# Softmax sums applied to the result of a pair of heads, and attention steps in groups of two units

### What is the reference?

```python
h = rms_norm(x, g_attn);  z = h @ w_in          # q, k, v of both branches, indexer, gates
# branch a: causal softmax attention (with 512 tokens all past blocks are chosen)
# branch b: causal softmax attention over the top-128 keys of an indexer
probs = jax.nn.softmax(logits, axis=-1)
o = einsum('...k,...kd->...d', probs, v)
merged = sigmoid(ga) * (o_a @ w_br_a) + sigmoid(gb) * (o_b @ w_br_b)
x = x + merged @ w_out
x = x + hier_moe(rms_norm(x, g_ffn), ...)       # 32 experts, top 2
x = x + sigmoid(rms_norm(x, g_ple) @ w_ple_gate) * (p @ w_ple_proj)
return rms_norm(x, g_final)
```

### What does the change do?

The probabilities stay unscaled. The inverted row sums of a unit are spread by GpSimd to 64 columns per head; after the fourth unit of a pair TensorE transposes the four tiles of spread sums (turn_s, bank 5), ScalarE copies them to SBUF and VectorE multiplies the pair's result by them; GpSimd then makes the high and low parts. The steps of attention come in groups of two units: scores of u and u+1, turn_p of u-3, pv of u-5 and u-4, turn_p of u-2. The transposes of q and k of the second branch stay between the last steps of the first. One semaphore of the tail is merged into another.

```diff
@@ -101,19 +101,17 @@
 
 def attention_steps(branch, between=()):
 
-    out, between = [], list(between)
-    for u in range(LAG, NU + LAG + 1):
-        if u < NU:
-            out.append(("scores", branch, u))
-        if u < NU + LAG:
-            out.append(("turn_p", branch, u - LAG))
-        if u > LAG:
-            out.append(("pv", branch, u - LAG - 1))
-        if u >= NU - 1:
-            out += between[:2]
-            between = between[2:]
-    assert not between
-    return out
+    step = lambda kind, *units: [(kind, branch, u) for u in units]
+    pairs = [list(between[n:n + 2]) for n in range(0, 8, 2)]
+    out = []
+    for u in range(LAG, NU, 2):
+        out += step("scores", *range(u, min(u + 2, NU))) + step("turn_p", u - LAG)
+        out += step("pv", *[v for v in (u - LAG - 2, u - LAG - 1) if v >= 0]) + step("turn_p", u - LAG + 1)
+        if u > LAG + 2 and (u - LAG) % NT == 0:
+            out += step("turn_s", (u - LAG) // NT - 1)
+    out += pairs[0] + step("pv", NU - 4) + step("turn_p", NU - 2) + pairs[1] + step("pv", NU - 3)
+    out += step("turn_p", NU - 1) + pairs[2] + step("pv", NU - 2) + pairs[3] + step("pv", NU - 1)
+    return out + step("turn_s", NH // 2 - 1)
 
 def front_steps():
 
@@ -220,7 +218,7 @@
              3: [("turn", "ix", 0)]}
 
 BESIDE_GATE = {0: [("turn_p", "b", NU - 2), ("pv", "b", NU - 3)], 1: [("turn_p", "b", NU - 1), ("pv", "b", NU - 2)],
-               2: [("pv", "b", NU - 1)], 3: []}
+               2: [("pv", "b", NU - 1), ("turn_s", "b", NH // 2 - 1)], 3: []}
 
 VB = [HALF_OF["z", "vb", i] for i in range(2)]
 
@@ -357,6 +355,7 @@
     kt_ = sb("kt", "qk", [P, NT, S], skip=8 * K)[:]
     v_sb = sb("v", "v", [P, NT, AW])[:]
     rope_t = sb("rope_t", "rope", [P, NT, NH, 2 * ROT])
+    sums_wide = sb("sums_wide", "rope", [P, 2, NT, P])
     work = sb("work", "work", [P, 9 * P])
     iqt = sb("iqt", "o", [P, NT, S], skip=8 * K)[:]
     ikt = sb("ikt", "ik", [P, S])
@@ -369,6 +368,7 @@
     ot_at = {"a": "o", "b": "stage"}
     ot_hi = {x_: sb(f"ot_{x_}_hi", ot_at[x_], [P, NT, S], F32R)[:] for x_ in "ab"}
     ot_lo = {x_: sb(f"ot_{x_}_lo", ot_at[x_], [P, NT, S], F32R, skip=8 * K)[:] for x_ in "ab"}
+    ot_sum = {x_: sb(f"ot_{x_}_sum", ot_at[x_], [P, NT, S], skip=8 * K)[:] for x_ in "ab"}
     merged = sb("merged", "qk", [P, KD, S])[:]
     inv_row = sb("inv_row", "work", [P, S])[:]
     inv_wide = sb("inv_wide", "work", [P, NT, P], skip=2 * K)[:]
@@ -590,6 +591,12 @@
             eng.wait_ge(sem_, value)
 
     BR = {"a": 0, "b": 1}
+
+    def exps_to(u, h):
+
+        if LAG <= u % NU < NU - 1:
+            return 2 * u + 2 * h + u % 2
+        return 2 * u + h + 1
 
     def turned_banks(eng, u, wait):
 
@@ -895,6 +902,8 @@
                 if (a, i) == ("qa", 0):
                     half_product(s, (act_hi, act_lo), 4 * i, beside_qa)
                     return
+                if (a, i) == ("vb", 0):
+                    drained(pe, ("ot", "a", NH // 2 - 1))
                 if a != "ix":
                     half_product(s, (act_hi, act_lo), 4 * i, (lambda t: beside_z(s, t)) if s in BESIDE_Z else None)
                     return
@@ -942,13 +951,23 @@
                 turned_banks(pe, s, claim)
                 if t == 2:
                     drained(pe, ("turn_p", a, i - 2, 1))
+                    if i > NT:
+                        drained(pe, ("ot", a, i // NT - 1))
                 for h in range(2):
-                    pe.wait_ge(p_scaled, 2 * u + h + 1)
+                    pe.wait_ge(exp_done, exps_to(u, h))
                     for j in range(t + 1):
                         at = (h * (t + 1) + j) * P
                         mm = pe.transpose(bank[4 + at // S][:, at % S:at % S + P], prob[u % len(prob)][:, h, j * P:(j + 1) * P], ident)
                     if h or t == NT - 1:
                         mm.then_inc(bank_filled[BANK[s + (h if t == NT - 1 else 0,)][0]], 1)
+            elif kind == "turn_s":
+                n = NH // 2 * BR[a] + i
+                pe.wait_ge(sums_spread, NT * (n + 1))
+                if i < NH // 2 - 1:
+                    drained(pe, ("turn_p", a, NT * (i + 1), 1))
+                for t in range(NT):
+                    mm = pe.transpose(bank[5][:, t * P:(t + 1) * P], sums_wide[:, n % 2, t, :], ident)
+                mm.then_inc(sums_turned, 1)
             elif kind == "pv":
                 (pair, t), u = unit(i), NU * BR[a] + i
                 if i == 0:
@@ -977,8 +996,8 @@
             elif kind in ("branch_a", "branch_b"):
                 x_ = kind[-1]
                 if a == 0:
-                    for pair in range(NH // 2):
-                        drained(pe, ("ot", x_, pair))
+                    pe.wait_ge(ot_low, NH // 2 * (BR[x_] + 1))
+                    drained(pe, ("ot", "b", NH // 2 - 1))
                 half_product_turned(s, (ot_hi[x_], ot_lo[x_]), 0)
             elif kind == "out":
                 if a == 0:
@@ -1327,6 +1346,8 @@
 
             u, w = NU * BR[s[1]] + s[2], (unit(s[2])[1] + 1) * P
             n = u % len(prob)
+            if u >= len(prob):
+                act.wait_ge(sums_spread, u - len(prob) + 1)
             drained(act, s + (h,))
             act.activation(prob[n][:, h, 0:w], prob[n][:, h, 0:w], ACT.Exp, bias=nm[:, n, h:h + 1], scale=-1.0,
                            accum_out=rs[:, n, h:h + 1]).then_inc(exp_done, 1)
@@ -1401,10 +1422,9 @@
                     act.copy(prob_t[u % len(prob_t)][:, 0:w], ps[:, 0:w]).then_inc(bank_drained[BANK[s + (0,)][0]], 1)
                 if i + LAG < NU:
                     exponent(("scores", a, i + LAG), 1)
-            elif kind == "pv":
-                if i % NT == NT - 1:
-                    pair = unit(i)[0]
-                    act.copy(ot_hi[a][:, pair, :], filled(act, ("ot", a, pair))).then_inc(turn_hi, 1)
+            elif kind == "turn_s":
+                act.wait_ge(sums_turned, 2 * (NH // 2 * BR[a] + i) + 1)
+                act.copy(ot_sum[a][:, i, :], bank[5]).then_inc(sums_turned, 1)
         act.dma_start(g_in[:], g_attn[0].rearrange("(k p) -> p k", p=P), allow_slow_non_contiguous=True).then_inc(gain_in, 16)
         act.wait_ge(eps_set, 1)
         act.activation(spare[:], eps[:, 0:1], ACT.Copy, scale=eps[:, 0:1])
@@ -1573,7 +1593,7 @@
 
         def tail_roots(t):
             act.wait_ge(tail_squared, t + 2)
-            act.activation(stat[:, 4 + t:6 + t], stat[:, t:t + 2], ACT.Sqrt, scale=1.0 / D, bias=eps[:, 0:1]).then_inc(tail_rms, 1)
+            act.activation(stat[:, 4 + t:6 + t], stat[:, t:t + 2], ACT.Sqrt, scale=1.0 / D, bias=eps[:, 0:1]).then_inc(rooted, 1)
 
         gate_split_high(0)
         gate_split_high(1)
@@ -1704,7 +1724,10 @@
                     dve.tensor_tensor_reduce(out=prob[n][:, h, 0:w], in0=ps[:, 0:w], in1=bias, scale=-HD ** -0.5,
                                              scalar=3.0e38, op0=ALU.add, op1=ALU.min, accum_out=nm[:, n, h:h + 1]
                                              ).then_inc(bank_drained[BANK[s + (h,)][0]], 1)
-                if i:
+                if 0 < i <= LAG:
+                    invert_sums(a, i - 1)
+                elif i > LAG and i % 2:
+                    invert_sums(a, i - 2)
                     invert_sums(a, i - 1)
             elif kind == "turn_p":
                 t, u = unit(i)[1], NU * BR[a] + i
@@ -1718,13 +1741,10 @@
                     filled(dve, s + (0,))
                     dve.tensor_copy(dst[:, 0:6 * P], psum[:, 4:6, :].rearrange("p b s -> p (b s)")[:, 0:6 * P]
                                     ).then_inc(bank_drained[BANK[s + (0,)][0]], 1)
-            elif kind == "pv":
-                if i % NT == NT - 1:
-                    ot = ("ot", a, unit(i)[0])
-                    n_turned[0] += 1
-                    dve.wait_ge(turn_hi, n_turned[0])
-                    dve.tensor_tensor(ot_lo[a][:, ot[2], :], bank[BANK[ot][0]], ot_hi[a][:, ot[2], :].bitcast(F32), ALU.subtract
-                                      ).then_inc(bank_drained[BANK[ot][0]], 1)
+            elif kind == "turn_s":
+                dve.wait_ge(sums_turned, 2 * (NH // 2 * BR[a] + i) + 2)
+                low = ot_sum[a][:, i, :]
+                dve.tensor_tensor(low, filled(dve, ("ot", a, i)), low, ALU.mult).then_inc(bank_drained[BANK["ot", a, i][0]], 1)
             elif kind in ("branch_a", "branch_b"):
                 gate = "gate_" + kind[-1]
                 for t in range(NT):
@@ -1785,7 +1805,7 @@
         def invert_sums(branch, i):
 
             u = NU * BR[branch] + i
-            dve.wait_ge(exp_done, 2 * u + 2)
+            dve.wait_ge(exp_done, exps_to(u, 1))
             dve.reciprocal(rs[:, u % len(prob)], rs[:, u % len(prob)]).then_inc(sum_inverted, 1)
 
         def topk_round(r):
@@ -2141,7 +2161,7 @@
             dve.wait_ge(tail_squared, t + 2)
             ms, sq, v, y, a = (stat[:, 4 * k + t:4 * k + t + 2] for k in range(5))
             half_mean(ms, v)
-            dve.wait_ge(tail_rms, t // 2 + 1)
```

(36 more changed lines are left out.)

### What does the profiler show before the change?

One profiled execution on the slowest core, in us unless ns is written; L12 is line 12 of the kernel. 1 busy time (PEld: TensorE's weight loads), 2 busy tenths in 40 slices (PEclk: granted clock), 3 DMA queues, 4 the chain that ended last, 5 costly groups with the idle time before them and its releaser, 6 DMA issues.

```text
span 996.7 us, 12099 instructions
## 1 busy us (share of the span) xinstructions
PE 967.7 (97%) x4818; PEld 593.6 (60%) x4818; DVE 380.4 (38%) x785; ACT 305.9 (31%) x536; POOL 134.7 (14%) x137
## 2 busy tenths in 40 slices
PE   8999999999999999999999999999998998999996
PEld 6776887676788888886434444444443443443475
DVE  4344896655353536327211111110111111013776
ACT  6445335746433214242111111111111111211555
POOL 0320234926500000000000100000000000001000
PEclk9999999999999999999999999999999999999998
DMA  9512230000082350856999999999999999999902
GB/s 333 183 49 79 85 92 2 2 1 2 1 296 85 94 195 7 350 201 249 414 391 423 419 421 421 422 421 420 421 420 420 421 420 422 415 421 405 369 1 85
DMA packets 59145, 256.05 MB, mean 257 GB/s; under 512 B 12222, under 2 KB 12862, under 8 KB 34000
## 3 DMA queue, kind: packets, MB, share of 16 engines
q1 hardware_dynamic: 50224, 248.26, 62.4%
q0 software_dynamic: 2560, 4.20, 1.1%
q10 hardware_dynamic: 6304, 2.80, 1.1%
HBM read 248.95 MB, written 10.49 MB: 260 GB/s over the span
## 4 chain that ended last, share of the span: by engine, by line
PE 81%; DMA 12%; DVE 2%; POOL 2%; ACT 2%; issue 0%; DVEq 0%; SPq 0%
PE psum L749 37%; PE psum L1119 17%; DMA slot<-in_w_up 12%; PE psum L1075 5%; PE psum L1139 4%; PE psum L1140 4%; PE psum L1095 1%; PE psum L1159 1%; PE psum L1261 1%; PE psum L1085 1%; PE psum L964 1%; PE psum L949 1%; PE psum L937 1%; POOL raw L2211 1%; PE psum L737 1%; PE psum L925 1%
## 5 line engine op out<-in xcount | busy, mean ns | idle before, releaser
L1119 PE MATMUL psum<-slot,xt 128*64 128x512 f32 x512 | 232.7, 598 | 10.1 <-DMA slot<-in_w_up 9.4
L1120 PE MATMUL psum<-slot,xt 128*64 128x512 f32 x512 | 232.9, 598 | 0.0
L1119 PEld LDWEIGHTS psum<-slot,xt 128*64 128x64 f32 x512 | 65.8, 137 | 131.9 <-issue 127.7
L1139 PE MATMUL psum<-slot,ht 128*64 128x512 f32 x256 | 115.9, 595 | 0.0
L1140 PE MATMUL psum<-slot,ht 128*64 128x512 f32 x256 | 115.9, 596 | 0.0
L749 PE MATMUL psum<-w_hi,act_hi 128*128 128x512 f32 x288 | 114.8, 399 | 0.3 <-DVE act_lo L1655 0.3
L2227 POOL DMA_INDIRECT pair_rows<-y,slot_pair x30 | 30.3, 1012 | 618.3 <-ACT y L1500 618.3
L749 PE MATMUL psum<-w_lo,act_hi 128*128 128x512 f32 x288 | 112.5, 391 | 0.0
L749 PE MATMUL psum<-w_hi,act_lo 128*128 128x512 f32 x288 | 112.3, 390 | 0.0
L574 DVE TENSOR_TENSOR w_lo<-raw,w_hi 128x2048 fp32r<-128x2048 f32 (+1 forms) x30 | 69.3, 2308 | 90.3 <-ACT w_hi L569 90.2
L1493 ACT ACTIVATE small<-psum,slot_inv 64x512 f32<-64x512 f32 x32 | 21.9, 684 | 250.3 <-PE psum L1120 249.3
(11 more groups left out here) (294 smaller groups left out, 1490.1 us busy)
## 6 DMA issues: line engine op xcount, KB each, us to landing
slot<-in_w_gate SPq DMA_DIRECT2D x64, 1024.0 KB, 21.2
slot<-in_w_up SPq DMA_DIRECT2D x64, 1024.0 KB, 20.7
slot<-in_w_down SPq DMA_DIRECT2D x64, 1024.0 KB, 22.0
raw<-in_w_in SPq DMA_DIRECT2D x21, 1024.0 KB, 5.1
raw<-in_w_out SPq DMA_DIRECT2D x4, 1024.0 KB, 5.7
pair_in<-pair_rows SPq DMA_DIRECT2D x4, 1024.0 KB, 14.8
slot<-in_w_ple_gate SPq DMA_DIRECT2D x4, 1024.0 KB, 12.3
rows_tok<-in_x SPq DMA_DIRECT2D x8, 256.0 KB, 5.2
```

The source lines that it names most:

```text
L1119: mm_g = pe.matmul(ps[FIRST:2 * FIRST, :], left, g[:, k, :], start=first, stop=last)
L1120: mm_u = pe.matmul(ps[0:FIRST, :], left, u[:, k, :], start=first, stop=last)
L1139: pe.matmul(ps[0:FIRST, :], left, w[:, k, 0:512], start=first, stop=last)
```

### What were the times without the change?

| what | value |
|---|---|
| time, median of 3 runs | 998.81 us (998.16 to 998.91) |
| span of the profiled execution | 996.7 us |
| TensorE busy | 967.7 us (97%) |
| VectorE busy | 380.4 us (38%) |
| ScalarE busy | 305.9 us (31%) |
| GpSimd busy | 134.7 us (14%) |
| chain that ended last: TensorE, DMA | 81%, 12% |
| DMA packets | 256.05 MB, mean 257 GB/s |

### Did it help?

Change in run time: +0.6%.

The changed kernel takes 1005.03 us (median of 4 runs, 1004.34 to 1005.63) against 998.86 us (998.16 to 1000.2) for the kernel before on the same chip: a ratio of 1.006, 95% interval 1.0042 to 1.0077. It is slower by about 6 us, as forecast in direction; the forecast was 1001.5 us with a range to 1004.5 us, so the loss is more than twice what was forecast and lies outside the range.

What follows compares the result with a forecast made beforehand. TensorE was taken to bound the kernel during attention, so delays arrive whole. Per branch -2.2 - 1.5 + 1.7 + 2.2 + 1.2 = +1.4 us, with 1.3 us once +4.1 us, taken as +2.7 us: 1001.5 us, range 997.0 to 1004.5.

Steps and rivals of the forecast that it cites:

- transposes of sums: Attention on TensorE: sixteen added transposes of the spread row sums per branch cost 1.7 us per branch.
- fewer changes of kind: TensorE in attention: grouping two units saves about 13 changes of 0.16 us per branch, 2.2 us per branch.
- old idle gone: TensorE in attention: with GpSimd's scaling off the path, at most 1.47 us of idle per branch goes.
- four waits behind the transposes of sums: Twice per branch, TensorE waits for ScalarE's copy and VectorE's multiply: 0.65 us, plus 0.45 us at the next bank.
- two waits at the start of each branch: First two probability transposes, side by side on one bank behind two exponentials: 1.2 us per branch.
- wait ahead of the v product of branch b: Second branch's v product starts only after the first's last sums are copied and multiplied: 1.3 us, once.
- taken: Whole kernel: the net slowdown finally forecast, +2.7 us, after lowering the summed +4.1 us for overlap.
- the discount: Attention: some old idle and new waits were said to overlap other work, so +4.1 us became +2.7 us.
- the saving: TensorE in attention: the gain from about 13 fewer changes of kind per branch, 2.2 us per branch.
- The way to the other side: Attention: ScalarE and VectorE keep up, new waits near zero, old ones gone: -2.7 us, 996.1 us; faster 0.20.

### Why was the prediction wrong in size?

The main cause of the measured outcome is that TensorE, which bounds attention, waits 6.5 us longer than before: its listed idle time rose from 2.92 to 9.42 us. With 32 extra transposes of sums at 0.107 us (3.4 us), less the 3.3 us that the fewer changes of kind leave, that is the 6.6 us by which attention of both branches grew (107.70 to 114.29 us from the first scores to the transpose behind the last), and it arrived whole at the end (998.86 to 1005.03 us). The 3.3 us is what the measured terms leave of the total; it was not measured by itself. Below, a unit is a pair of heads on one tile of 128 rows, and a change of kind is the step of TensorE from one kind of group (scores, transposes, products with v) to another. The terms, as forecast and as the trace after has them:

| term | forecast, us | measured, us |
|---|---|---|
| fewer changes of kind | -4.4 | -3.3 (by subtraction) |
| old idle gone | -3.0 | -2.9 |
| transposes of sums | +3.4 | +3.4 |
| four waits behind the transposes of sums | +4.4 | +4.3 |
| two waits at the start of each branch | +2.4 | +3.7 |
| wait ahead of the v product of branch b | +1.3 | +1.4 |
| sum | +4.1 | +6.6 |
| taken | +2.7 | |

- **The direction and the mechanism were right.** It was forecast that the copy and the multiply behind the transposes of sums would stall TensorE, that the first two transposes of probabilities would collide on their bank, and that one wait would stand ahead of the v product. All three are in the trace. Moving the transposes of sums one place forward, ahead of the transpose of the second unit, shortened attention by 3.0 us; moving the wait of the v product to its second tile, by 1.6 us; taking the first group of two apart, by 1.6 us. No run had all three moves at once.
- **The step that failed is the discount.** The sum was +4.1 us, and 1.4 us was taken off "as some of the old idle and the new waits overlap other work". The trace shows no such overlap: the old idle was already counted as gone, and the new waits are idle time of the engine that bounds the stage. Where the waits behind the transposes of sums shrank from 1.07 to 0.32 us, four times, attention became shorter by just that, 3.0 us. Of the 3.9 us between the +2.7 us taken and the +6.6 us measured, the discount is 1.4 us, the waits at the start 1.3 us and the saving 1.1 us.
- **The waits at the start of a branch were mis-sized**, 1.2 us forecast per branch and 1.84 to 1.90 us measured. The forecast had the wait of the second transpose of probabilities (1.05 to 1.11 us) but not the 0.79 us ahead of it, where the scores of unit 4, now moved up, find the bank of unit 2 not yet left by VectorE.
- **The saving was mis-sized**, 4.4 us forecast and 3.3 us left by the sum. The count was right: the places at which TensorE goes from one shape of operands to another (64 by 128, 128 by 128, 128 by 64) fell from 46 to 33 per branch. What is missing is mostly short waits that the matmul rows don't list. In every second group the transpose of a two-tile unit now follows that of a three-tile unit with only products with v in between, and both use one bank. Twenty records of these products then take 1.38 to 1.39 us (184.82 to 186.21) where twenty others, with no such wait behind them, take 1.24 us (179.79 to 181.03). The rows of VectorE and of the weight loads show that the transposes start when VectorE's copy has left the bank, 0.06 us after its end:

```profile
185.20 0.95 DVE L1742 COPY gain<-psum 128x768 f32<-128x768 f32 x1
186.21 0.42 PEld L960 LDWEIGHTS psum<-cst,small 128*128 128x128 f32 x4 [0.32 <-DVE gain L1742]
```

  In these rows (start, length, engine, line) a weight load (PEld) behind a change of kind without a wait has 0.17 us of idle time, here 0.30 to 0.32 us. There are six such places, 0.15 us each, and two at which a four-tile transpose waits 0.11 us for ScalarE's copy (scores of 0.75 us from start to start in place of 0.64 us): 1.1 us in all. That this is the missing 1.1 us is an estimate from the rows; around the listed waits the rows leave out some hundredths more, and no run took these waits away.
- **Two terms came out right with a wrong working.** The waits behind the transposes of sums were forecast as two each, 0.65 us there and 0.45 us at the next bank; the trace has 1.07 us at the first and 0.15 us or less at the second, so that the sum agrees by luck. And of the 1.47 us of old idle per branch, which was to go with GpSimd's scaling, only 0.33 us ended with GpSimd, the rest (0.44, 0.25 and 0.45 us) with ScalarE; the 0.44 us stands at the place that now waits for 1.05 us.
- **The way to the other side did not occur** because ScalarE took its steps in order: the copy of the sums stood behind an eviction and an exponential, and began 0.6 us after its input was there. ScalarE is busy for 29.18 us of 42.32 us in branch a. The queue at one moment counted, not the share. Even with the copy ahead of both, 0.32 us of each wait was left, and the kernel took 1002.83 us, 0.39% over before.
- **Groups or sums?** Each costs time alone. With the groups alone and GpSimd's scaling kept, the kernel took 1001.43 us, 0.28% over before: 2.85 us came from fewer changes of kind, but 5.44 us of idle time was added. With the sums on the result alone, in the old order, it took 1011.5 us, 1.3% over before; part of that is TensorE's clock, which fell to its lower level after two of the four waits of 1.81 us. So the two parts do not add up (attention grew by 2.6 and 12.6 us, against 6.6 us with both). With both, GpSimd no longer holds up the groups, the waits behind the sums are shorter (1.07 us), and the granted clock stays at 1.00.

That a change of kind costs time is in the rows of both kernels: 0.16 to 0.21 us between scores (64 rows by 128 columns), transposes (128 by 128) and products with v (128 by 64). The Trainium skill, "TensorEngine Tiling (Array Packing)", section "Key Properties", says that changing the tiling mode, and not just the tile, drains TensorE. The trace agrees in so far as two groups of the same shape cost less between them, 0.01 to 0.08 us; the draining itself no row shows. A transpose of sums directly behind a transpose of probabilities costs no change of its own: the two groups and the change behind them take 0.81 us for six records (181.03 to 181.84), as a single group of six does (0.80 us in the kernel before).

### What carries over to other kernels?

A scaling moved from the operands to the result removes work from a slow engine, but it puts a serial chain (transpose, copy, multiply) on the engine that bounds the stage; place its first link where the copying engine has nothing queued ahead, and count the work between it and the next user of its bank, in every group, the last ones too. Steps put side by side save the changes between them and ask twice in a row for what one step asked for once: look at the bank that the second of them needs. Once the terms are read from rows of the engine that bounds the stage, take their sum, with no discount for an overlap that no row shows. And look for waits in the rows of the weight loads too: here those of the matmuls left out about 1 us.

### What did the runs show of the hardware?

- Short idle stretches can lower TensorE's clock, and do not always. With the sums on the result alone TensorE waited four times for 1.81 to 1.82 us. Behind the first of these waits in each branch the granted clock fell to its lower level: in branch a, after 2.19 us busy of 4, it had a mean of 0.57 over the next 4 us, and matmuls of the same shape took longer (scores of three tiles 1.32 us, start to start, in place of 0.85 us). Behind the second, after 2.18 us busy of 4 in branch a, it stayed at 1.00, and so it did behind two waits of 1.61 us in the kernel with the transposes of sums one group later, and with waits of 1.07 us in the changed kernel, in a branch busy for 36.68 us of 42.32 us. What makes the difference is not shown.
- A group of matmuls that waits for VectorE's multiply starts 0.26 us after the multiply's end, in four kernels (183.79 to 184.05 us in the changed one, 184.20 to 184.46 us with the transposes of sums one place forward). Behind VectorE's copy of 768 columns it is 0.06 us (186.15 to 186.21 us), behind ScalarE's copy of 512 columns 0.05 us (173.01 to 173.06 us), in the changed kernel. Why the multiply's is longer is open.
